# Differential attention: the mask enters the scores' banks by a product with the identity, and maxima and exponentials read PSUM

### What is the reference?

```python
sc = jnp.einsum('bqhcd,bkhcd->bhcqk', qb, k).astype(jnp.float32) * scale
qpos = i * BLOCK + jnp.arange(BLOCK)
causal = kpos[None, :] <= qpos[:, None]
...
p = jax.nn.softmax(jnp.where(causal, sc, -jnp.inf), axis=-1)
wts = p[:, :, 0] - lam * p[:, :, 1]
return jnp.einsum('bhqk,bkhe->bqhe', wts.astype(v.dtype), v)
```

### What does the change do?

For stages of kind A the mask and the identity are copied once, rounded to fp32r. Two matmuls per unit, identity times mask, 384 columns each, open the two score banks, and the score products add onto them. VectorE no longer writes masked scores: four reductions per unit, one for each half and segment, read the banks. The exponentials read the banks too, so that whatever overwrites a score bank now waits for the exponentials (`p_ready`) and not for the negated maxima. Stages of kind B and C are as they were.

```diff
--- before.py
+++ after.py
@@ -222,6 +222,8 @@
         sin_t = sb("sin_t", [P, T])
         a_mask = sb("a_mask", [P, 384])
         c_mask = sb("c_mask", [P, 384])
+        a_mask_r = sb("a_mask_r", [P, 384], F32R)
+        ident_r = sb("ident_r", [P, P], F32R)
         sinks = sb("sinks", [P, 16])
         lam = sb("lam", [P, 2])
         blocks = sb("blocks", [P, 32])
@@ -888,7 +890,8 @@
                     act.activation(stat[:, 12:16], stat[:, 12:16], ACT.Exp)
                 for k, (lo_c, hi_c) in enumerate(((0, 256), (256, 384))):
                     for h in range(2):
-                        ins = act.activation(pr[:, h, lo_c:hi_c], sc[:, h, lo_c:hi_c], ACT.Exp,
+                        src = score_banks(st, u)[h][:, lo_c:hi_c] if st["key"][0] == "A" else sc[:, h, lo_c:hi_c]
+                        ins = act.activation(pr[:, h, lo_c:hi_c], src, ACT.Exp,
                                              bias=stat[:, 4 + 2 * k + h:5 + 2 * k + h],
                                              accum_out=stat[:, 8 + 2 * k + h:9 + 2 * k + h])
                 ins.then_inc(p_ready, 1)
@@ -1687,16 +1690,21 @@
 
             def masked(st, u):
                 kind, stat, sc = st["key"][0], stat_of[u % 2], sc_of[u % 2]
-                mask = a_mask if kind == "A" else c_mask
                 dve.wait_ge(s_ready, st["att"] + u + 1)
                 if u >= 2:
                     dve.wait_ge(p_ready, st["soft"] + u - 1)
                     dve.wait_ge(w_ready, st["soft"] + u - 1)
-                for h in range(2):
-                    link(dve.tensor_tensor(sc[:, h, :], score_banks(st, u)[h][:, 0:384], mask[:, :], ALU.add))
-                chained()
-                for k, (lo_c, hi_c) in enumerate(SEG):
-                    link(dve.tensor_reduce(stat[:, 2 * k:2 * k + 2], sc[:, :, lo_c:hi_c], AX_X, ALU.max))
+                if kind == "A":
+                    for k, (lo_c, hi_c) in enumerate(SEG):
+                        for h in range(2):
+                            link(dve.tensor_reduce(stat[:, 2 * k + h:2 * k + h + 1], score_banks(st, u)[h][:, lo_c:hi_c],
+                                                   AX_X, ALU.max))
+                else:
+                    for h in range(2):
+                        link(dve.tensor_tensor(sc[:, h, :], score_banks(st, u)[h][:, 0:384], c_mask[:, :], ALU.add))
+                    chained()
+                    for k, (lo_c, hi_c) in enumerate(SEG):
+                        link(dve.tensor_reduce(stat[:, 2 * k:2 * k + 2], sc[:, :, lo_c:hi_c], AX_X, ALU.max))
                 chained()
                 if kind == "C":
                     sk = sinks[:, 2 * u:2 * u + 2].unsqueeze(1).broadcast_to([P, 2, 2])
@@ -2099,6 +2107,8 @@
             def lambda_columns():
 
                 dve.wait_ge(lam_ready, 1)
+                dve.tensor_copy(a_mask_r[:, :], a_mask[:, :])
+                link(dve.tensor_copy(ident_r[:, :], ident[:, :]))
                 for i in range(2):
                     link(dve.tensor_tensor(lam[:, i:i + 1], lam_s[:, 2 * i + 1:2 * i + 2], lam_s[:, 2 * i:2 * i + 1],
                                            ALU.subtract))
@@ -2326,10 +2336,16 @@
                         pe.wait_ge(nb_ready, u)
                 else:
                     pe.wait_ge(roped, st["rots"] + rotated(kind, u))
-                    if st["soft"] + u:
+                    if kind == "A":
+                        pe.wait_ge(p_ready, st["soft"] + u)
+                    elif st["soft"] + u:
                         pe.wait_ge(negm_ready, st["soft"] + u)
                 if u == SCORES_MOVE[kind]:
                     pe.wait_ge(proj_ready, st["evac"] + (4 if kind == "C" else EVACS[kind]))
+                if kind == "A":
+                    for h in range(2):
+                        pe.matmul(banks[h][:, 0:384], ident_r[:, :], a_mask_r[:, :], start=True, stop=False,
+                                  skip_group_check=True)
                 for h in range(2):
                     rows = slice(64 * h, 64 * h + 64)
                     if kind == "B":
@@ -2337,8 +2353,10 @@
                         last = pe.matmul(banks[h][:, 256:384], K[rows, u, P:T], Q[rows, u, P:T], start=True, stop=True)
                     else:
                         keys = K[rows, u, :] if kind == "A" else KD[rows, u // 4, :]
-                        pe.matmul(banks[h][:, 0:256], Q[rows, u, P:T], keys, start=True, stop=True)
-                        last = pe.matmul(banks[h][:, 256:384], Q[rows, u, 0:P], keys[:, 0:P], start=True, stop=True)
+                        opens = kind == "C"
+                        pe.matmul(banks[h][:, 0:256], Q[rows, u, P:T], keys, start=opens, stop=True, skip_group_check=True)
+                        last = pe.matmul(banks[h][:, 256:384], Q[rows, u, 0:P], keys[:, 0:P], start=opens, stop=True,
+                                         skip_group_check=True)
                 last.then_inc(s_ready, 1)
 
             def weight_banks_free(st, u, outs):
@@ -2422,7 +2440,7 @@
                     if kind == "B":
                         pe.wait_ge(nb_ready, SCORES_MOVE[kind])
                     else:
-                        pe.wait_ge(negm_ready, st["soft"] + SCORES_MOVE[kind])
+                        pe.wait_ge(p_ready if kind == "A" else negm_ready, st["soft"] + SCORES_MOVE[kind])
                         pe.wait_ge(wTs_ready, st["soft"] + WEIGHTS_MOVE[kind])
                     pe.wait_ge(ot_ready, st["att"] + WEIGHTS_MOVE[kind])
                 if c == 0 and q == 3 and kind == "A":
```

### What did one profiled run look like?

One profiled execution on the slowest core, in us unless ns is written; L12 is line 12 of the kernel. 1 busy time (PEld: TensorE's weight loads), 2 busy tenths in 40 slices (PEclk: granted clock), 3 DMA queues, 4 the chain that ended last, 5 costly groups with the idle time before them and its releaser, 6 DMA issues.

```text
span 2537.1 us, 46504 instructions
## 1 busy us (share of the span) xinstructions
PE 2421.6 (95%) x19275; PEld 2325.5 (92%) x19275; DVE 1750.9 (69%) x2240; ACT 1197.2 (47%) x1488; POOL 99.5 (4%) x168
## 2 busy tenths in 40 slices
PE   5999899999999998899998999999998899998998
PEld 5999888999999988899987999889997799987998
DVE  7787788777777865555586755777657666686665
ACT  5334854433433654333455434655335543556433
POOL 2110000010010000000000000110000000000000
PEclk8999999999999999999999999999999999999999
DMA  8886455787687432355433555325552255443552
GB/s 314 318 306 242 154 187 208 252 289 271 239 286 277 160 133 79 118 200 184 152 145 117 182 182 182 133 101 182 183 183 97 84 199 198 150 149 117 190 191 100
DMA packets 75417, 471.49 MB, mean 186 GB/s; under 512 B 8616, under 2 KB 9000, under 8 KB 26664
## 3 DMA queue, kind: packets, MB, share of 16 engines
q1 hardware_dynamic: 56288, 400.79, 43.8%
q0 software_dynamic: 18432, 67.12, 7.5%
q10 hardware_dynamic: 584, 2.00, 0.2%
HBM read 468.83 MB, written 1.05 MB: 185 GB/s over the span
## 4 chain that ended last, share of the span: by engine, by line
PE 81%; DVE 9%; ACT 6%; issue 3%; DMA 1%; SPq 0%; ACTq 0%; DVEq 0%
PE bank L2135 23%; PE bank L2137 23%; PE bank L2136 22%; ACT w_hi L615 2%; PE bank L2146 2%; PE bank L2141 2%; DVE w_lo L1243 2%; PE bank L2142 2%; ACT ARENA L891 1%; DVE ARENA L1432 1%; DVE ARENA L1699 1%; DVE ARENA L1696 1%; PE bank L2213 1%; PE bank L2219 1%; DVE XT L1346 1%
## 5 line engine op out<-in xcount | busy, mean ns | idle before, releaser
L1243 DVE TENSOR_TENSOR w_lo<-w_raw,w_hi 128x2048 fp32r<-128x2048 f32 x369 | 845.6, 2293 | 357.2 <-ACT w_hi L615 356.2
L615 ACT ACTIVATE w_hi<-w_raw 128x2048 fp32r<-128x2048 f32 x371 | 707.9, 1911 | 545.7 <-PE bank L2137 535.1
L2135 PE MATMUL bank<-h_hi,w_hi 128*128 128x256 f32 x3376 | 950.4, 282 | 0.7 <-issue 0.3
L2137 PE MATMUL bank<-h_hi,w_lo 128*128 128x256 f32 x3376 | 941.0, 279 | 0.0
L2136 PE MATMUL bank<-h_lo,w_hi 128*128 128x256 f32 x3376 | 939.9, 278 | 0.0
L2135 PEld LDWEIGHTS bank<-h_hi,w_hi 128*128 128x128 f32 x3376 | 633.3, 188 | 8.4 <-issue 7.8
L2136 PEld LDWEIGHTS bank<-h_lo,w_hi 128*128 128x128 f32 x3376 | 633.7, 188 | 3.6 <-issue 3.3
L2137 PEld LDWEIGHTS bank<-h_hi,w_lo 128*128 128x128 f32 x3376 | 634.2, 188 | 0.0
L2135 PE MATMUL bank<-d_hi,w_hi 128*128 128x256 f32 x1920 | 545.6, 284 | 18.5 <-DVE d_lo L1599 9.2
L2137 PE MATMUL bank<-d_hi,w_lo 128*128 128x256 f32 x1920 | 540.4, 281 | 0.0
L2136 PE MATMUL bank<-d_lo,w_hi 128*128 128x256 f32 x1920 | 540.1, 281 | 0.0
(11 more groups left out here) (383 smaller groups left out, 2355.0 us busy)
## 6 DMA issues: line engine op xcount, KB each, us to landing
w_raw<-in_ws SPq DMA_DIRECT2D x371, 1024.0 KB, 4.8
ada_wbuf<-in_ada POOLq DMA_DIRECT2D x128, 512.0 KB, 5.3
ARENA<-in_first SPq DMA_DIRECT2D x8, 1024.0 KB, 20.0
work<-in_x SPq DMA_DIRECT2D x1, 1024.0 KB, 9.8
ARENA<-in_wax ACTq DMA_DIRECT2D x1, 1024.0 KB, 4.7
out_y<-ARENA SPq DMA_DIRECT2D x4, 256.0 KB, 2.1
ARENA<-in_wg ACTq DMA_DIRECT2D x1, 768.0 KB
c_rows<-in_c SPq DMA_DIRECT2D x1, 512.0 KB, 5.4
```

What stands on the lines that cost most here:

```text
L615: act.activation(w_hi[:, slot, :], w_raw[:, slot, :], ACT.Copy).then_inc(hi_ready, 1)
L1243: dve.tensor_tensor(w_lo[:, s, :], w_raw[:, s, :], w_hi[:, s, :].bitcast(F32), ALU.subtract).then_inc(lo_ready, 1)
L2135: pe.matmul(o, whi, xhi, start=start, stop=False, skip_group_check=True)
L2137: return pe.matmul(o, wlo, xhi, start=False, stop=stop, skip_group_check=True)
```

### How fast was the old version?

| what | value |
|---|---|
| median of three | 2538.01 us (2534.19 to 2540.05) |
| profiled execution, its own time | 2538.91 us |
| span of the profile | 2537.1 us, 46504 instructions |
| TensorE (PE) busy | 2421.6 us, 95% |
| VectorE (DVE) busy | 1750.9 us, 69% |
| ScalarE (ACT) busy | 1197.2 us, 47% |
| chain that ended last | PE 81%, DVE 9%, ACT 6%, issue 3%, DMA 1% |
| granted TensorE clock, mean | 0.983 of full speed |

### What did the forecast say?

TensorE was taken to set the A stages' pace, VectorE counting only where TensorE waits: +5.6 us products, -4.6 us back, plus half a microsecond for copies, giving 2539.5 us, between 2532 and 2546.

### What happened to the run time?

The edit hardly moved the run time (-0.43%).

| what | before | after |
|---|---|---|
| median | 2543.15 us (16 runs, 2534.19 to 2547.12) | 2532.93 us (16 runs, 2512.97 to 2544.66) |
| ratio | 1 | 0.9957, 95% interval 0.9936 to 0.9978 |
| span of the profiled execution | 2537.1 us | 2542.8 us |

By the medians of this set the kernel became 0.4% faster, while the one profiled execution of after is longer than that of before. Single executions of after scatter over 32 us, so the difference has to be found by stages.

The account below looks back on a forecast made before the run.

Parts of the forecast that it names:

- The cost of the products: On TensorE in A stages: two fp32r products per unit, 0.18 us each, 2.8 us per stage, 5.6 us for both.
- The relief of VectorE: Per A-stage unit: mask additions of 1.03 us removed, maxima about 1.3 instead of 1.02 us, so 0.75 us goes.
- The give-back ahead of the first output quarter: At the A stage's end, earlier last maxima shorten TensorE's 2.42 us pause: 2 to 2.5 us back per stage.
- The forecast net at this place: Both A stages: 5.6 us added by products less 4.6 us given back, +1 us.
- the sum: Whole change: +5.6 - 4.6 = +1 us, plus half a microsecond for the two rounded copies.
- the wait behind ScalarE that follows it: After the first output quarter's pause: absorbs part of the delay from also waiting for exponentials, 1.45 us and more.
- The two copies: Rounded copies of mask and identity add half a microsecond at the opening.
- The strongest way to the other side: Shorter loop removes most of the 2.42 us pause and neighbours, exponentials' wait hidden: 8 us back, 2534 us; faster by over 0.2%: 0.24.

### Why was the prediction wrong: its account ended at the first output quarter?

The forecast was a kernel slower by 1.5 us: 5.6 us for the products, 4.6 us back, half a microsecond for two copies. The sixteen executions of each kernel gave a median lower by 10.2 us.

**The main cause.** The kernel became faster because the two differential-attention stages take 8.4 us less (137.6 to 132.9 and 134.4 to 130.7 us; in a second pair of traces 8.1 us less). Against it stands stage C, the one attention stage of kind C, which the change doesn't touch and which took 3.6 and 3.8 us more in the same two pairs. Half of the 8.4 us, 4.2 us, is TensorE's clock: before the change, four pauses of TensorE (0.3, 1.9, 2.4 and 0.9 us within some 10 us) stood at the end of the projections, and the granted clock was 0.50 for 10.2 us in both stages, in both traces; after the change one pause of 2.4 us and one of 0.25 us are left, and the clock stayed at 1.00 in both stages, in both traces. The price was measured by filling the pauses of the old kernel with idle products without moving a wait: the two stages then took 267.8 us instead of 272.0. The rest, 4.2 us, goes with the earlier end of the softmax: the last exponentials end 94.2 us after the stage's start (the last update of the residual x by the stage before) instead of 96.1, and the sixth value product, which follows them 1.9 to 2.0 us later in both kernels, starts at 96.2 instead of 98.0 us (94.0 instead of 95.8 in the second stage). That is 3.6 us for both; 0.6 us is left without a place. The link between the two is ScalarE's order of work: the product waits for a copy that ScalarE makes behind the exponentials. What makes the exponentials earlier is the mask additions that VectorE no longer does: put back into the new kernel as dead work, they brought the two stages from 263.6 to 269.8 us, and the first output quarter came 1.8 and 2.2 us later.

**Point by point.**

- The cost of the products was right. 0.18 us each and 2.8 us per stage were forecast; two take 0.35 us in the chain, and the last scores come 2.7 us later.
- The relief of VectorE was right and a little small where it ends in the first exponential: 0.75 us per unit forecast, 0.92 us measured from the start of the masking to the first exponential (2.30 to 1.38 us). With the two mask additions put back as dead work 6.2 of the 8.4 us were gone, so it is mainly this time, and not the reading of PSUM by ScalarE, that brings the gain. The Trainium skill, "VectorE: DVE Perf Modes", section "Specifications", says that ScalarE sits closer to PSUM and VectorE closer to SBUF. The traces agree in direction only: an exponential of 256 columns took 0.47 us from PSUM against 0.51 and 0.49 from SBUF, and the four maxima from PSUM 1.15 us against 1.01 us for two from SBUF, where the number of instructions changed as well.
- The give-back ahead of the first output quarter was right in kind, and its size was 2.7 us per stage where 2 to 2.5 were forecast: that quarter starts 94.3 us after the stage's start in both kernels, so the products are paid for by shorter pauses to 0.1 us. The forecast net at this place, +1 us for both stages, was measured as 0.1 us, and as 0.6 us in the second pair of traces.
- The step that failed is the sum, which stopped there. It counted the pause before the first output quarter as the only place where VectorE and ScalarE set TensorE's pace, and took the wait behind ScalarE that follows it as something that absorbs a delay. That wait hangs on the same exponentials, which became earlier by 1.9 us and not later: 3.6 us that the sum didn't have. The forecast also held no term for the clock, though the granted clock of 0.50 for 10 us around and after the pause stood in the trace: 4.2 us more. Together 7.8 of the 8.4 us.
- The two copies were put at half a microsecond at the opening. The trace has them in the third stage, at 461.0 us: 0.35 and 0.22 us of VectorE. That stage took 197.1 and 197.3 us before and 197.3 and 197.5 us after, so no more than 0.3 us can be theirs.
- The strongest way to the other side, 8 us back and 2534 us, doesn't add up: 2538.0 + 5.6 + 0.5 - 8 is 2536.1 us. That its 2534 us lies near the measured median (2532.93 us) is chance, since the sixteen executions of the old kernel had their median at 2543.15 and not at 2538.0 us. Its mechanism, most of the 2.4 us pause and its neighbours gone, holds in part: the longest pause stayed at 2.4 us, and the sum of the pauses fell by 2.9 us per stage, 5.7 us in all.

**How far the whole-kernel time bears this out.** The 16 executions that gave 0.9957 (0.9936 to 0.9978) mean 11 us less, and a later set of 10 gave 0.9990 (0.9971 to 1.0010), about 3 us less. Over both sets the mean of 26 executions of the new kernel is 2533.7 us (scatter 8.1 us), of 45 of the old kernel in the same sets 2541.2 us (scatter 4.8 us): 7.5 us less, with a standard error of 1.7 us (the root of 8.1²/26 + 4.8²/45). That fits the 8.4 us of the A stages and also what is left of them after stage C, 4.3 to 4.8 us; the whole-kernel times can't tell the two apart. Taken singly the two sets lie far apart, 10.9 and 3.0 us by their means, and why is open. The profiled execution of the new kernel was its slowest (2544.66 us), and the difference of the two spans, +5.7 us, is the A stages' -8.4 us and 14.1 us in unchanged stages: 3.6 us of stage C, which came in both pairs, 6.6 us of the last feed-forward stage, and the rest spread over the others.

### What carries over to other kernels?

When work moves from one engine to another at a place where a busy engine waits for the end of a chain, follow the chain past the first wait that it ends: each later wait on the same event may move with it, and has to be priced too. Put the granted clock of that stretch among the terms: a pause that is only shortened can give back more than its length. And where a difference of 0.3% is looked for in a kernel of many stages, compare stage by stage between marks that both traces have, the unchanged stages included, and take a second trace of each kernel; here the one pair of spans pointed the wrong way, and an unchanged stage gave back part of the gain both times.

### What did the runs show of the hardware that was not expected?

**Two paces of the same stream of matmuls at full clock.** The feed-forward stages of the second half of the kernel are the same program four times over. Matmuls started in equal stretches of three of them (150, 150 and 130 us; us, PE busy and count, clock, DMA share, GB/s), before:

```profile
1420.00:1570.00 150.00, 150.00 (x1276) 1.00 0.53 189
...
2050.00:2200.00 150.00, 150.00 (x1326) 1.00 0.56 199
2370.00:2500.00 130.00, 130.00 (x1150) 1.00 0.55 201
```

and after:

```profile
1420.00:1570.00 150.00, 150.00 (x1276) 1.00 0.53 189
...
2050.00:2200.00 150.00, 150.00 (x1326) 1.00 0.55 196
2370.00:2500.00 130.00, 130.00 (x1106) 1.00 0.54 191
```

By the distances of starts in the trace the pace is 117.8 ns or 113.3 ns a matmul, constant within a stage, with TensorE never idle and the clock at 1.00 in both. A stage takes 193.5 or 186.9 us accordingly (191.7 or 185.1 the last), and which one it is changed from execution to execution of the same kernel. Four such stages make a spread of 26 us. Nothing in the traces tells what chooses the pace; no run tried it.

**Which pauses lower the clock.** A single pause of 2.4 us, with one of 0.25 us behind it, left the clock at 1.00 in four of four stages. Four pauses of 5.5 us in all brought 10.2 us at 0.50 in four of four. A single pause of 2.77 us or of 4.19 us brought 3.4 us at 0.50 in two of two stages each; a pause of 2.15 us behind filled ones brought it in one of two, and two pauses of 2.4 and about 2 us brought none in one stage and 6.8 us in another. So the length of the longest pause doesn't order the outcomes.

**A stage that nobody touched changes with it.** Stage C took 107.2 us with 10.2 us at half clock in both traces of the old kernel, 110.8 and 111.0 us with 20.5 and 23.9 us in both of the new one. The new code isn't needed for it: with only fillers added to the A stages of the old kernel, C took 109.2 us with 20.5 us at half clock in two of two traces, and every other kernel whose A stages were altered had C at 109.0 to 110.9 us with 20.5 or 23.9 us of it. So about 2 us go with every change in the A stages that was tried; for the other 1.6 to 1.8 us of the new kernel, and for why the clock falls at other places, no run gives a cause. The next change to such a kernel may win or lose as much here as in the stage that it is made for.
